# A first output projection whose last four blocks go from plain fp32 to three passes over halves

**Profile.** One profiled execution on the slowest core, in us unless ns is written; L12 is line 12 of the kernel. 1 busy time (PEld: TensorE's weight loads), 2 busy tenths in 40 slices (PEclk: granted clock), 3 DMA queues, 4 the chain that ended last, 5 costly groups with the idle time before them and its releaser, 6 DMA issues.

```text
span 468.7 us, 7177 instructions; the slowest of 8 cores (465.6 to 468.7 us)
## 1 busy us (share of the span) xinstructions
PE 453.4 (97%) x2806; PEld 393.3 (84%) x2806; DVE 212.2 (45%) x397; ACT 220.5 (47%) x396; POOL 182.6 (39%) x114
## 2 busy tenths in 40 slices
PE   3799999999999999999999999999999999999997
PEld 2588878877788779778898899999999998788785
DVE  2588354435455467566643344333333221525322
ACT  4673563633425644887322555444444742335600
POOL 0004023303323205587710539988888820011300
PEclk9899999999999999999999999999999999999999
DMA  7990444132013023212743545555555599961001
GB/s 139 236 297 16 134 152 164 50 131 91 0 53 129 0 91 97 92 47 37 233 134 93 197 162 180 180 184 185 186 184 181 184 301 347 349 225 52 1 0 47
DMA packets 22602, 65.13 MB, mean 139 GB/s; under 512 B 3244, under 2 KB 7468, under 8 KB 22568
## 3 DMA queue, kind: packets, MB, share of 16 engines
q1 hardware_dynamic: 22568, 64.67, 43.2%
HBM read 62.04 MB, written 0.52 MB: 133 GB/s over the span
## 4 chain that ended last, share of the span: by engine, by line
PE 91%; DVE 3%; DMA 2%; issue 1%; ACT 1%; SPq 1%; DVEq 0%
PE ps L1702 15%; PE ps L1703 14%; PE ps L1704 14%; PE ps L2170 9%; PE ps L2072 9%; PE ps L1931 6%; PE ps L1730 3%; PE ps L1909 3%; PE ps L1760 3%; PE ps L1746 3%; DMA xin<-in_x 2%; PE ps L2155 1%; PE ps L2239 1%; PE ps L1714 1%; PE ps L1781 1%
## 5 line engine op out<-in xcount | busy, mean ns | idle before, releaser
L487 POOL TENSOR_TENSOR weights_a<-weights_in_a,weights_a 128x1024 fp32r<-128x1024 f32 x44 | 105.1, 2403 | 117.3 <-ACT weights_a L635 117.1
L1703 PE MATMUL ps<-xl,weights_a 128*128 128x258 f32 (+3 forms) x376 | 111.6, 297 | 0.0
L1703 PEld LDWEIGHTS ps<-xl,weights_a 128*128 128x128 f32 x376 | 71.1, 189 | 1.5
L1702 PE MATMUL ps<-xh,weights_a 128*128 128x258 f32 (+3 forms) x200 | 64.2, 321 | 0.0
L1704 PE MATMUL ps<-xh,weights_a 128*128 128x258 f32 (+3 forms) x200 | 61.8, 309 | 0.0
L635 ACT ACTIVATE weights_a<-weights_in_a 128x1024 fp32r<-128x1024 f32 x44 | 46.1, 1054 | 30.8 <-DMA weights_in_a<-in_w 30.8
L1702 PE MATMUL ps<-xl,weights_a 128*128 128x258 f32 (+1 forms) x176 | 50.0, 284 | 0.0
L1704 PE MATMUL ps<-xl,weights_a 128*128 128x258 f32 (+1 forms) x176 | 49.5, 281 | 0.0
L1134 DVE TENSOR_TENSOR split_a<-ps,split_a 128x512 fp32r<-128x512 f32 (+1 forms) x32 | 21.0, 656 | 56.2 <-ACT split_a L654 56.2
L2072 PE MATMUL ps<-weights_a,xh 128*128 128x512 f32 x128 | 35.5, 407 | 10.2 <-ACT weights_a L766 7.4
L1702 PEld LDWEIGHTS ps<-xh,weights_a 128*128 128x128 f32 x200 | 37.6, 188 | 7.1 <-issue 5.6
(11 more groups left out here) (275 smaller groups left out, 940.9 us busy)
## 6 DMA issues: line engine op xcount, KB each, us to landing
weights_in_a<-in_w SPq DMA_DIRECT2D x70, 512.0 KB, 4.5
weights_in_b<-in_w SPq DMA_DIRECT2D x20, 512.0 KB, 4.6
weights_in_c<-in_w SPq DMA_DIRECT2D x8, 512.0 KB, 10.1
xin<-in_x SPq DMA_DIRECT2D x7, 512.0 KB, 11.3
vback<-vtok SPq DMA_DIRECT2D x4, 448.0 KB, 3.5
weights_in_a<-in_w SPq DMA_DIRECT2D x12, 128.0 KB, 9.0
xs<-in_x SPq DMA_DIRECT2D x1, 1032.0 KB, 10.3
weights_in_e<-in_w SPq DMA_DIRECT2D x2, 512.0 KB, 12.5
```

What stands on the lines that cost most here:

```text
L487: pool.tensor_tensor(wlo[s][:, :, :], wraw[s][:, :, :], whf[s][:, :, :], ALU.subtract).then_inc(sig(f"w_lo{s}"), 1)
L1702: pe.matmul(dst, whi[s][:, k, :], a, start=(n == 0), stop=False)
L1703: pe.matmul(dst, whi[s][:, k, :], z, start=False, stop=False)
```

**Old kernel.**

| | us |
|---|---|
| median of 3 runs | 469.18 (468.65 to 470.41) |
| the profiled execution, its own time | 470.51 |
| its span on the slowest core (core 0) | 468.7 |
| spans of all cores | 465.6 to 468.7 |
| TensorE busy | 453.4 (97% of the span) |
| TensorE weight loads | 393.3 (84%) |
| ScalarE busy | 220.5 (47%) |
| VectorE busy | 212.2 (45%) |
| GpSimd busy | 182.6 (39%) |
| DMA from HBM | 62.04 MB read, mean 133 GB/s |

**Task.**

```python
# end of the first block
mixed = jnp.concatenate([y_pool, y_sb, y_mem], axis=-1)      # [1, 1024, 1024], all float32
x = x + jnp.einsum('bse,ed->bsd', mixed, w_out[l])           # the first output projection

# start of the second block
h = rmsnorm_2(x, ln_g)                                       # x * rsqrt(mean(x*x) + eps) * g
b_gate, c_gate, u, z = jnp.split(h @ w_in, 4, axis=-1)       # 1024 -> 4096: 32 weight blocks of 128 columns
```

**Patch.** Blocks o4 to o7 leave the set `PLAIN` and go through `project` with halves of the weights and of the mixed inputs. What is new is: ScalarE writes the high parts of the eight input chunks (`mixed_hi`) into `xh`, which is free by then; VectorE writes the low parts (`mixed_lo`); ScalarE makes the high parts of the four weight blocks, o4 and o5 ahead of the input halves, o6 and o7 in the steps c = 1 and c = 2; GpSimd makes their low parts ahead of n0's. o0 to o3 stay as they were. `parts(t, hi, lo, width)` returns the two functions that cut the halves out of a tile.

```diff
-PLAIN = B_V + tuple(range(B_MEM, B_MEM + 4)) + tuple(range(B_OUT1, B_OUT1 + KC))
+PLAIN_OUT1 = 4
+PLAIN = B_V + tuple(range(B_MEM, B_MEM + 4)) + tuple(range(B_OUT1, B_OUT1 + PLAIN_OUT1))
...
+X_MIX_HI, X_MIX_LO = 0, W
...
# GpSimd
             attention_gate(3)
-            for b in range(B_CONV, SPLIT):
+            for b in range(B_OUT1 + 4, SPLIT):
                 weight_lo(b)
...
# ScalarE
             output_low(UNITS // 2 - 1)
             gate_act(7)
 
+            def mixed_hi(n):
+                k = MIX_ORDER[n]
+                if n == 0:
+
+                    ready(sc, "A5")
+                    sc.wait_ge(sig("halo_mixed"), 1)
+                if n == 3:
+
+                    ready(sc, "pm1")
+                if k < 2:
+                    emptied(sc, f"pm{k}")
+                elif k < 2 + PAIRS:
+                    sc.wait_ge(sig("y_mixed"), k - 1)
+                else:
+                    sc.wait_ge(sig("m_mixed"), k - 5)
+                sc.activation(xh[:, k, X_MIX_HI:X_MIX_HI + W], ybuf[:, k, :], ACT.Copy).then_inc(sig("mix_hi"), 1)
+
+            copy_hi(B_OUT1 + 4)
+            copy_hi(B_OUT1 + 5)
+            for n in range(KC):
+                mixed_hi(n)
...
                 if c:
                     square(c - 1)
+                if c in (1, 2):
+                    copy_hi(B_OUT1 + 5 + c)
                 if KC <= c + LATE < KC + 4:
                     copy_hi(B_OUT1 + c + LATE)
...
# VectorE
+            def mixed_lo(n):
+                k = MIX_ORDER[n]
+                ve.wait_ge(sig("mix_hi"), n + 1)
+                ve.tensor_tensor(xh[:, k, X_MIX_LO:X_MIX_LO + W], ybuf[:, k, :],
+                                 xh.bitcast(F32)[:, k, X_MIX_HI:X_MIX_HI + W], ALU.subtract).then_inc(sig("mix_lo"), 1)
+
+            for n in range(KC):
+                mixed_lo(n)
             ve.wait_ge(sig("xs_in"), 16)
...
# TensorE
             def out1(c, first=0, last=KC):
                 b, use = B_OUT1 + c, f"o{c}"
                 s = SLOT[b]
+                if c >= PLAIN_OUT1:
+                    project(b, use, *parts(xh, X_MIX_HI, X_MIX_LO, W), first, last,
+                            chunks=("mix_lo", 0) if c == PLAIN_OUT1 else None, order=MIX_ORDER)
+                    return
```

**Predicted.** TensorE's instruction stream was taken as the bound. Faster matmuls (-2.28 us) plus a stand in n0 (+0.64) gave -1.64 us: 467.5 us from the median of 469.18, range 466.0 to 469.8.

**Effect.** The edit hardly moved the run time (-0.21%).

The changed kernel takes 468.31 us (median of 22 runs) against 469.30 for the kernel before in the same runs: a ratio of 0.9979, 95% interval 0.9969 to 0.9988. That is about 1.0 us (0.6 to 1.5) faster. The forecast was 467.5 us, 1.64 us faster, inside a range of 466.0 to 469.8. (A few executions of every kernel lie 15 us and more above the rest because a die ran at a lower clock; no ratio here contains them.)

The account below looks back on a forecast made before the run.

Parts of the forecast that it names:

- What bounds the kernel, and the matmuls: TensorE's stream bounds; o4 to o7 at 2.91 us a block instead of 3.48 save 2.28 us.
- The work ahead of o4: Before o4: input halves ready near 251.1 us, wanted at 257.06; 6 us of cover, cost nothing.
- o6 and o7: Weight halves of these blocks come in time: 2.5 us remain before o6, more before o7; no wait.
- The stand in n0: TensorE waits in n0 for the last chunk's `h1_lo`, held up through n3's load and copy: 0.64 us, range 0 to 0.9.
- the third rival: n3's load collides with n1's and n2's, holding up o6's and o7's evacuations: slower, 470.2 or 471.6 us; 7%.
- Behind n0: After n0 everything is released by TensorE's progress, so the rest of the span moves by what is left; no new wait.
- The second rival: The gain is taken up by a wait in the stage behind 386 us: 469.2 us, no change; 15%.
- The sum: Core 0: -2.28 + 0.64 = -1.64 us, giving 467.5 us from the median, 0.35% faster.
- The first: No stand in n0, since the load lands early as on core 2: whole 2.28 us gained, 466.9 us; 25%.
- The fourth: New matmuls in o4 to o7 run at 2.61 us a block; stand grows to 1.24, 466.9 or 465.7 us; 3%.

Follow-up runs that it names:

- the side work alone: Changed kernel with all halves made and waited for, but o4 to o7 multiplied plain with the weights' high part alone; ratio 1.0006 against the kernel before.
- six blocks: Changed kernel with o2 to o7 taking halves and ScalarE's copies for n1 to n3 later; ratio 1.0064, 3 us slower than the kernel before.
- the second: The changed kernel measured again without edit, against the kernel before; ratio 0.9946, 2.5 us faster.
- the kernel with six blocks and the wait: o2 to o7 take halves, copies for n0 to n3 later, GpSimd waits after o2's low part for VectorE's input halves; ratio 0.9932 against the kernel before.

**Why the prediction was right, and where it was not.**

- **What bounds the kernel, and the matmuls.** Right. Four blocks took 2.27 us less (23.85 against 26.12 from o1 to n0), as forecast at 2.28 from the pace of n0 and n1 in the earlier trace rows. The rule of the Trainium skill (FP8 and Floating Point Precision, TensorE Precision Notes), by which 3.48 us would have gone, is not borne out by the rows at this width.
- **The work ahead of o4.** Its cover was right: TensorE never waited there, and the side work alone costs nothing (1.0006). The eight input copies took 2.56 us (forecast 2.4 to 3.9, taken 3.3). The subtractions were mispriced: not 0.43 us each but seven at 0.41 and one at 2.38, from first start to last end 4.74 us (they overlap a little). With 6 us of cover that was free here; with six blocks, where all eight took 8.95 us, it was 3.7 us of waiting.
- **o6 and o7.** Right for TensorE, which did not wait for them.
- **The stand in n0.** The place was right (TensorE on `h1_lo` in n0, by core from nothing upward), the size was not. The term taken was 0.64 us, with a range of 0 to 0.9. Measured: 0 to 1.83, 0.87 in the mean, 1.56 on the slowest core of the profile. Two steps made it too small. First, the sum followed one load only, n3's. ScalarE runs in order, and each of the loads ahead of it, n0's, n1's and n2's, can take its place; n2's took 6.3 to 6.6 us on three cores where the earlier trace rows show no wait for it at all. The earlier trace rows gave 3.3 to 4.9 us, but for slots 4 and 5 of core 0 only: before the change, too, n0's load took 4.8 to 6.0 us over the cores. I had named the closer issue of loads in the third rival, but for n3's alone, and held it unlikely.

  Second, five evacuations at 1.98 us a block follow n0's copy and end 10.13 us after it begins. The change leaves the moment at which n0's load is issued where it was, behind o2, but takes all of the 2.28 us off TensorE's way from there to n0's last chunk (18.02 us on core 0 before, 15.75 on core 2 after), twice the 1.14 us that the sum took off n3's. The experiments that moved copies showed it: with n3's moved chains still start at n0's and n1's loads, with n1's and n2's moved too at n0's alone, and moving n0's ended the stand. That the 0.64 us lies near the means of 0.87 and 0.52 is luck: it was worked out for n3's load, which starts the chain on only two of the 13 cores that stand in the two profiles of this kernel.
- **Behind n0.** Right: 191.7 to 192.5 us against 191.6 to 192.3, and no new wait. The second rival falls.
- **The sum.** -1.64 us was forecast, -1.0 (0.6 to 1.5) measured in the first comparison, -2.5 in the second. The forecast lies between them, outside the interval of the first and just inside that of the second (1.55 to 3.5). It also took the stand of the slowest core as the one that counts; the runs show the gain as a fall of the average core, with the slowest 1.3 us above it in both comparisons.
- **The rivals.** The first (no stand, 2.28 us) is true of core 6 alone in the first profile, and of two cores in the second. The third (loads collide, slower) has its mechanism in part, in the wrong load, and never near the 2.28 us that it needed (1.83 at most). The fourth (2.61 us a block) falls: the pace is 2.91.

Not settled: why n2's load takes 6 us and more on some cores. It is issued 2.91 us after n1's where it was 3.48. Every case of 6.0 to 7.0 us is of a kernel in which o4 takes halves, while in the four profiles where o4 is plain or keeps its old pace it took 3.2 to 5.1 us; but in the same kernels, on other cores, it also took 3.6 to 5.6. Nor is it only n2's: n0's load took up to 6.0 us in the kernel before, n1's up to 6.4 in the changed one. No run took the other loads away to test it.

**What to carry to other kernels.**

When a faster engine stays the bound, write down every chain that must end at a fixed point of its stream, and count the cover of each again at the new pace: here a chain of one load, its copy and five evacuations of 1.98 us had, by the sum above on every core, 1.9 us or more to spare under matmuls at 3.48 us a block, and none at 2.91 where the load took 6 us. On an engine that runs in order, a copy that waits for a load belongs behind the work that others wait for, and the load ahead of it matters as much as the last one. Price a wait that differs by core from the rows of all cores, not of one: here its mean came off the gain of the average core, and the runs do not show that the slowest core paid more than that.

**What the runs showed of the hardware.**

- **A subtraction of VectorE and a low part of GpSimd exclude each other here.** The subtraction of the input halves reads two operands in SBUF. In the changed kernel, core 4:

```profile
L1510 DVE TENSOR_TENSOR xh<-ybuf,xh x8: 414/414/2382, 247.4 to 251.7; 128x258 fp32r<-128x258 f32 x8
```

  Seven take 414 ns and one 2,382, just while GpSimd makes a low part of 2.36 us. Beside four low parts in a row the eight took 8.95 us, and 2.79 us where GpSimd was made to wait for them. The Trainium skill (SBUF — State Buffer, SBUF: two separate sides) states that the port pair which the two share is locked for a whole instruction, also against a VectorE operation with two SBUF inputs when GpSimd reads SBUF, and that the other side then waits. The rows agree. I had read the 0.43 us of the earlier trace rows from an operation with one operand in PSUM, to which this does not happen: in the kernel with six blocks and the wait such an addition took 0.42 us in the middle of a low part (core 6, at 253.65 us).
- **Two long waits of TensorE cost more than their length.** With six blocks, after two waits of 1.8 and 1.9 us, the granted clock was 0.59 over the next 4 us on core 2, with matmuls at 0.215 instead of 0.121 us, which cost 1.5 us more. After the single waits of up to 1.4 us in n0 of the changed kernel it stayed at 1.00.
